# Mamba-2 branch of a hybrid layer: groups re-timed by a slot, first weights loaded a stage earlier, first convolution tap on ScalarE

**Profiler page.** One profiled execution on the slowest core, in us unless ns is written; L12 is line 12 of the kernel. 1 busy time (PEld: TensorE's weight loads), 2 busy tenths in 40 slices (PEclk: granted clock), 3 DMA queues, 4 the chain that ended last, 5 costly groups with the idle time before them and its releaser, 6 DMA issues.

```text
span 2613.3 us, 37545 instructions; the slowest of 8 cores (2584.7 to 2613.3 us)
## 1 busy us (share of the span) xinstructions
PE 2048.6 (78%) x11496; PEld 1005.0 (38%) x11496; DVE 1374.8 (53%) x1891; ACT 1072.6 (41%) x1886; POOL 575.7 (22%) x616
## 2 busy tenths in 40 slices
PE   7729989989896368778687786768778574999996
PEld 7614444444444123333233333333333231444442
DVE  0262545555553367767576776867767570111125
ACT  0123445353532245545455464544546342232213
POOL 0002333333331031121312213121221310001225
PEclk9759999999986788878787797978888677999999
DMA  5372104040100401111110111101110017356232
GB/s 157 112 170 33 19 20 56 21 57 21 29 21 21 61 9 22 22 18 19 16 25 15 24 19 18 19 15 25 19 22 11 8 24 211 66 123 158 58 145 113
DMA packets 161921, 131.84 MB, mean 50 GB/s; under 512 B 40210, under 2 KB 152850, under 8 KB 161299
## 3 DMA queue, kind: packets, MB, share of 16 engines
q1 hardware_dynamic: 93090, 97.86, 11.9%
q0 software_dynamic: 68640, 31.59, 10.8%
HBM read 134.27 MB, written 26.74 MB: 62 GB/s over the span
## 4 chain that ended last, share of the span: by engine, by line
PE 53%; DVE 17%; issue 13%; ACT 8%; DMA 4%; POOL 2%; POOLq 2%; DVEq 1%; SPq 1%; ACTq 0%
PE ps_all L1628 7%; PE ps_all L1073 7%; PE ps_all L379 6%; PE ps_all L368 4%; PE ps_all L1620 4%; PE ps_all L1082 4%; PE ps_all L195 3%; DVE s_acc L1363 3%; PE ps_all L1097 3%; PE ps_all L1095 2%; DVE s_Ms L1373 2%; POOLq L129 2%; DVE s_gi L1382 2%; PE ps_all L401 1%; DMA s_wst<-w_ret_o 1%
## 5 line engine op out<-in xcount | busy, mean ns | idle before, releaser
L1073 PE MATMUL ps_all<-s_hT,s_wxS 128*128 128x512 bf16 (+1 forms) x1216 | 320.9, 419 | 109.0 <-DVE s_Sf L1438 47.3
L1363 DVE SCALAR_TENSOR_TENSOR s_acc<-s_raw,s_vecs,s_acc 128x2308 f32<-128x2308 f32 (+1 forms) x128 | 328.0, 2563 | 7.5
L379 PE MATMUL ps_all<-s_wR,s_hT 128*128 128x512 bf16 x1088 | 258.7, 390 | 12.1 <-ACT s_Gs L543 11.8
L1628 PE MATMUL ps_all<-s_yB,s_wo 128*128 128x512 bf16 x1024 | 234.0, 382 | 22.6 <-ACT s_wo L1653 22.6
L1073 PEld LDWEIGHTS ps_all<-s_hT,s_wxS 128*128 128x128 bf16 x1216 | 124.2, 110 | 254.3 <-issue 168.8
L1248 ACT ACTIVATE s_raw<-ps_all 128x512 f32<-128x512 f32 (+1 forms) x152 | 85.2, 561 | 308.1 <-PE ps_all L1073 305.1
L1373 DVE TENSOR_TENSOR s_Ms<-ps_all,s_Dec 128x1024 bf16<-128x1024 f32 x128 | 156.1, 1219 | 81.0 <-PE ps_all L1108 52.1
L1502 POOL TENSOR_TENSOR s_xwf<-s_XB,s_wall 128x256 bf16<-128x256 bf16 x136 | 103.8, 764 | 410.5 <-PE ps_all L1180 409.9
L1502 POOL TENSOR_TENSOR s_xwb<-s_XB,s_wall 128x256 bf16<-128x256 bf16 x136 | 118.7, 883 | 281.2 <-ACT s_XB L1290 149.6
L1082 PE MATMUL ps_all<-s_hT,s_wzS 128*128 128x512 bf16 x512 | 137.2, 429 | 49.4 <-ACT s_szT L1267 41.6
L379 PEld LDWEIGHTS ps_all<-s_wR,s_hT 128*128 128x128 bf16 x1088 | 106.4, 100 | 139.1 <-issue 42.6
(11 more groups left out here) (208 smaller groups left out, 3856.5 us busy)
## 6 DMA issues: line engine op xcount, KB each, us to landing
s_wst<-w_mod SPq DMA_DIRECT2D x12, 1024.0 KB, 5.2
s_xt<-x SPq DMA_DIRECT2D x16, 512.0 KB, 4.2
s_wR<-w_in POOLq DMA_DIRECT2D x8, 1024.0 KB, 13.1
yrT_scr<-s_yT SPq DMA_DIRECT2D x32, 256.0 KB, 2.4
...
```

What stands on the lines that cost most here:

```text
L379: ins = pe.matmul(ps, lhsT=hT[:, kc, tt * 128:(tt + 1) * 128], rhs=wR[2 if kind == "v" else 3][:, kc, :], start=(kc == 0), stop=(kc == 7))
L1073: ins = pe.matmul(ps[:, 0:w], lhsT=wx[k % 2][:, kc, :], rhs=hT[:, kc, t0:t0 + w], start=(kc == 0), stop=(kc == 7))
L1363: dve.scalar_tensor_tensor(out=acc[:, u:2308], in0=raw[k % 2][:, u + kk:2308 + kk], scalar=wk, in1=acc[:, u:2308], op0=ALU.mult, op1=ALU.a ...
L1628: ins = pe.matmul(bank(u % 2), lhsT=wo[n % 2][:, kc, f * 128:(f + 1) * 128], rhs=yB[:, tb, kc, :], start=(kc == 0), stop=(kc == 15))
```

**Timings so far.**

| | us |
|---|---|
| median of 3 runs | 2615.11 |
| lowest, highest | 2610.62, 2617.4 |
| the profiled execution, its own time | 2614.35 |
| span of its slowest core (core 7) | 2613.3 |
| spans of its 8 cores | 2584.7 to 2613.3 |
| mean granted TensorE clock of its cores | 0.861 to 0.877 |

**Reference program.**

```python
h = rmsnorm(x) * (1 + scale) + shift
q, k, v, g, z, xbc, dt, gt = split(h @ w_in)
xbc = silu(dwconv_centred(xbc, ssd_conv_w) + ssd_conv_b)      # 5 taps, 4096 channels
xs, bm, cm = split(xbc)                                       # 2048, 1024, 1024
a[d] = softplus(dt + bias)[d] * A[d]; v[d] = xs * dt[d]       # d = forward, backward
# per group: chunkwise scan, forward (with the diagonal) and backward (without)
y = intra(cm, bm, v, a) + inter(cm, states)
s_new = exp(a_sum) * s + bm^T (exp(a_sum - a) * v)
ys = (y + D * xs) * silu(z)                                   # z: gate projection
ys = ys * rsqrt(mean(ys * ys over the group)) * ssd_norm_w
```

**Change tried.**

1. `wx` and `wz` move from `stage_s` to a stack that lives from the end of `stage_r`, and the first three weight loads are issued by GpSimd in `stage_p`, behind that of `wdt`.
2. A convolution's first tap is made by ScalarE (`first_tap`, `acc = w0 * raw`, Identity with a scale per partition), right behind the Silu of the convolution before; VectorE starts with tap 1.
3. Slots: gate units in every fourth slot (c = 3, 7, 11, 15), none after slot 15; the last projection blocks one slot earlier; a forward state four chunks ahead instead of three; `root` in odd slots and `finish` a slot or more behind it; the scores between the two gate units; `conv` on ScalarE ahead of the gate and the square, right behind the state copy.
4. Recurrence: uses banks 4 and 5 instead of 0 and 1, `Sb32` has four buffers instead of two; its first two steps are issued ahead of the gate units of slot 15, `exponents(g, 0)` ahead of it and `exponents(g, 1)` within it; `finish` 6 and 7 stand within it; GpSimd makes `dD` (two buffers, its own scratch tile) in slot 6 and loads `wz` at step 12.

The same operations are done on the same data: 32 first taps change engine, nothing else is added or left out. Cut to its core:

```diff
@@ stage_p, on_pool
                 pool.dma_start(out=wdt[:], in_=w_in_v[:, :, 12288:12352]).then_inc(*ct.slot("wdt", 0, 0))
+                pool.dma_start(out=wx[0][:], in_=w_in_v[:, :, 8192 + 16 * 128:8192 + 17 * 128]).then_inc(*ct.slot("ws", 0, 0, 0))
+                pool.dma_start(out=wx[1][:], in_=w_in_v[:, :, 8192:8320]).then_inc(*ct.slot("ws", 1, 0, 1))
+                pool.dma_start(out=wz[:], in_=w_in_v[:, :, 6144:6400]).then_inc(*ct.slot("ws", 2, 0, 4))
@@ stage_s, slot_units
-                    out = [("p", g, k, b) for b in ((0, 1), (2,), (3,), (4,))[j]]
+                    out = [("p", g, k, b) for b in ((0, 1), (2,), (3, 4), ())[j]]
...
-                if c in (7, 11, 15):
-                    out += [("z", g, (c - 7) // 4, 0), ("z", g, (c - 7) // 4, 1)]
+                if c % 4 == 3:
+                    out += [("z", g, c // 4, 0), ("z", g, c // 4, 1)]
@@ on_pe, a slot
-                            if c < 14:
-                                fwd_state(G, c + 3)
-                            if c >= 2 and c % 2 == 0:
-                                squares(G, c // 2 - 1)
                             outputs(G, c)
-                        for u in slot_units(G + 1, c):
+                            if c >= 4 and c % 4 == 0:
+                                fwd_state(G, c + 3)
+                        new = slot_units(G + 1, c)
+                        for u in new:
...
+                        if G >= 0:
+                            if c >= 2 and c % 2 == 0:
+                                squares(G, c // 2 - 1)
+                            if c < 14 and (c % 4 != 3 or G == 7):
+                                scores(G, c + 2)
+                            if c < 13 and c % 4 != 3:
+                                fwd_state(G, c + 4)
+                        if c == 15 and G < 7:
+                            back_state(G + 1, 0)
+                            back_state(G + 1, 1)
+                        for u in new:
+                            if u[0] == "z":
                                 z_unit(u)
-                        if G >= 0 and c < 14:
-                            scores(G, c + 2)
-                    if G < 7:
-                        z_unit(("z", G + 1, 3, 0))
-                        z_unit(("z", G + 1, 3, 1))
+                                if u[3] == 0 and G >= 0 and c < 14:
+                                    scores(G, c + 2)
@@ on_act
+                def first_tap(g, k):
+                    w0 = vecs[:, V_CONVW + chan(g, k):V_CONVW + chan(g, k) + 1]
+                    u = 0 if k < 3 else 260
+                    act.wait_ge(*ct.at("raw", g, k, len(nblocks(k)) - 1))
+                    if k > 0:
+                        act.wait_ge(*ct.at("conv", g, k - 1))
+                    elif g > 0:
+                        act.wait_ge(*ct.at("conv", g - 1, 3))
+                    act.activation(out=acc[:, u:2308], in_=raw[k % 2][:, u:2308], func=AF.Identity, scale=w0).then_inc(*ct.step("tap0", g, k))
...
-                            if c >= 2 and c % 2 == 0:
-                                root(G, c // 2 - 1)
+                            if c >= 3 and c % 2 == 1:
+                                root(G, (c - 3) // 2)
+                            if c < 14:
+                                fwd_copy(G, c + 2)
+                        if c % 4 == 3 and G < 7:
+                            conv(G + 1, c // 4)
+                            if c < 15:
+                                first_tap(G + 1, c // 4 + 1)
@@ on_dve
-                        dve.tensor_scalar(out=acc[:, u:2308], in0=raw[k % 2][:, u:2308], scalar1=wk, scalar2=None, op0=ALU.mult).then_inc(*ct.step("tap", g, k, 0))
...
+                    if kk == 1:
+                        dve.wait_ge(*ct.at("tap0", g, k))
...
-                            if c < 14:
+                            if j == 0 and c >= 4:
                                 fwd_update(G, c + 3)
-                            if c >= 2 and c % 2 == 0:
-                                finish(G, c // 2 - 1)
+                            if c >= 4 and c % 2 == 0:
+                                finish(G, c // 2 - 2)
...
+                        if G >= 0 and c < 13 and j < 3:
+                            fwd_update(G, c + 4)
```

More of the change, by code:

```diff
@@ L940, in stage_s @@
             Sf_st = [sb("Sf_st%d" % i, [128, 256], BF16, ph) for i in range(2)]
-            Sb32 = [sb("Sb32_%d" % i, [128, 256], F32, ph) for i in range(2)]
+            Sb32 = [sb("Sb32_%d" % i, [128, 256], F32, ph) for i in range(4)]
             Sf32 = [sb("Sf32_%d" % i, [128, 256], F32, ph) for i in range(2)]
@@ L961, in stage_s @@
             onesb = sb("onesb", [128, 128], BF16, ph)
-            dD = sb("dD", [128, 2, 4, 128], BF16, ph)
+            dD = [sb("dD%d" % i, [128, 2, 4, 128], BF16, ph) for i in range(2)]
+            dDt = sb("dDt", [128, 4, 128], F32, ph)
             epsc = sb("epsc", [128, 1], F32, ph)
@@ L1171, in back_state @@
                     elif g > 0:
-                        pe.wait_ge(*ct.at("Dec", g - 1, 15, s))
+                        pe.wait_ge(*ct.at("gi" if s == 0 else "Ms", g - 1, 15))
                     pe.wait_ge(*ct.at("xwb", g, s))
-                    pe.matmul(bank(s % 2)[:, 0:256], lhsT=XB[g % 2][:, bwd_tiles[s], 256:384], rhs=xwb[s % 4][:], start=True, stop=True).then_inc(*ct.step("bmm", g, s))
+                    pe.matmul(bbank(s)[:, 0:256], lhsT=XB[g % 2][:, bwd_tiles[s], 256:384], rhs=xwb[s % 4][:], start=True, stop=True).then_inc(*ct.step("bmm", g, s))
                 def fwd_state(g, t):
@@ L1221, in on_pe @@
                     exponents(g, 0)
+                    for s in range(17):
+                        if s >= 2:
+                            back_state(g, s)
+                        if s in fwd_steps:
+                            fwd_state(g, fwd_steps.index(s))
+                        if s == 8 and G >= 0:
+                            squares(G, 7)
+                        if s in raw_steps and g < 7:
+                            project(("p", g + 1, 0, raw_steps.index(s)))
+                        if s == 9:
+                            exponents(g, 1)
                     scores(g, 0)
                     inter(g, 0)
-                    exponents(g, 1)
                     scores(g, 1)
@@ L1294, in back_copy @@
                     act.wait_ge(*ct.at("badd", g, s))
-                    act.activation(out=Sb_st[:, 16 - s, :], in_=Sb32[s % 2][:], func=AF.Copy).then_inc(*ct.step("Scopy", g, s))
+                    act.activation(out=Sb_st[:, 16 - s, :], in_=Sb32[s % 4][:], func=AF.Copy).then_inc(*ct.step("Scopy", g, s))
                 def fwd_copy(g, c):
@@ L1533, in on_pool @@
                             weights(G + 2, c // 4 - 2)
-                        if c == 2 and G >= 0:
-                            weights(G + 1, 4)
                     if G == 7:
@@ L1751, in emit_program @@
                 wall = sb("wall", [128, 2, 18, 32], F32, mid)
+                wz = sb("wzS", [128, 8, 256], BF16, mid)
+                wx = [sb("wxS%d" % i, [128, 8, 128], BF16, mid) for i in range(2)]
                 ecs = sb("ecs", [128, 16, 2, 32], F32, mid)
```

175 lines of the change are left out of this document (79 added, 96 removed).

**Predicted.** No engine is full; VectorE is nearest, TensorE next, and the two stop each other. Savings 20.5 + 5 + 138.6 + 4 = 168 us, against 2614.35, gave 2446 us; range 2375 to 2525.

**Effect.** New time over old: 0.9446, so faster.

The changed kernel takes 2467 us, 0.9446 of the time before (95% interval 0.9423 to 0.9469): some 145 us less, where 168 were forecast. The 2467 is the middle of 2465.8 and 2468.7; a third execution took 2472.0 and would make it 2469. In some executions, of every kernel, the cores of one die run slower at a lower clock: all times here are medians of the others, and the one trace from such an execution, that of "root in the same slot", is read on a core of the undisturbed die.

What follows compares the result with a forecast made beforehand.

Steps and rivals of the forecast that it cites:

- The group: Each of seven groups between the eight recurrences: 155.75 - 40.8 + 21, about 136 us, so -19.8 each, -138.6 in all.
- (a): Block's last slot: the forward state's bank waits for ScalarE's table load, Silu, first tap, gate copy; VectorE waits 2.2 us.
- (b): Behind that: ScalarE's second gate copy, square, table load, decays, bank copies delay the next forward state, 1 us or so.
- What comes back: Waits the new order brings back in each group: +21 us, taken as 5 to 33, the least certain term.
- (e): TensorE's half-clock stretches, no longer all hidden in stalls: three or four longer projection blocks a group, 5 us.
- (c): Two projection blocks in a block's third slot: 1 us.
- (d): After slot 15 the forward state waits for Silu and gate copy; small waits end the recurrence: 3.5 us together.
- 1: Rival: all waits go and VectorE alone sets the group at 118 us, 2320 us in all; chance 0.07.
- rival 3: TensorE's clock is granted less when denser, 0.81: +8 us a group, 2502 us; chance 0.11.
- 4: Rival: TensorE falls to half clock for most of a group, mean 0.55, 2729 us; chance 0.04.
- 5: Rival: no change, stalls only move or a removed wait returns in the recurrence, 2600 to 2620 us; chance 0.03.
- Rival 2: ScalarE's Silu, first tap, gate and decays set every block at 30 us; bounded at 2508 us; chance 0.12.

Runs made afterwards that it cites:

- root in the same slot: The changed kernel with root, square sum and `ysT` of pairs 0 to 6 back in the slot right behind the pair: 2503 us, 0.959 of before.

**Why the prediction was right or wrong.**

**Weights in preparation, -20.5:** right, 20 measured with the loads moved alone.

**The first group's preparation, -5:** 78.0 to 75.3 us on core 0, -2.7. The gain without the tap is -7.5, as worked out (70.5); the tap's price, put at 2.5 for three, was 4.8 for four. Ahead of the first convolution, which the sum left out, VectorE's second tap starts 1.6 us later after the first matmul than with its own first tap; in the three places behind, it starts 0.8, 2.0 and 0.8 us later, where the difference of the durations gave 0.8.

**The group, -19.8:** the total was near, -16.1, 139.6 for 136, but one step in it failed: "First tap on ScalarE: -5.6 us of VectorE a group", together with the sentence that ScalarE's tap matters only where it stands in the chain. Under (a) the prediction itself charged 2.2 us a block for that chain, and never set the two against each other; they nearly cancel (5.6 to 6.6). The runs show +6.5: re-timing alone takes the group from 155.7 to 133.1, -22.6, and the tap gives 6.5 back. (a)'s chain was well sized: up to that `Sf` VectorE waited 1.51 + 1.07 = 2.6 us. The rest of the price stood in (b), put at 1 us: behind the tap stand also the table load, decays and bank copies, and the waits there came to 2.5 us in the block shown (2.24, and 0.27 before the gating), 1.5 and 2.9 in the other two.

By the Trainium skill, in ScalarE: Activation LUTs, section Rules for kernel authors, multiplications belong on VectorE. The runs agree here, 2419 against 2467, though I had set the rule aside; on the kernel before, the move cost 0.2% only.

**`ysT`, -22.9:** the waits went as forecast, but they are not additive. Put back by parts they are worth 3 us a group each, although 9.6 and 7.9 us of waits return.

**What comes back, 21:** idle time was close (31.6 us a group, forecast 29.9), in part by luck. Of the six groups before, beside the earlier trace rows:

```profile
L1433 DVE TENSOR_TENSOR s_Tf<-s_Sf,s_ET 128x256 f32<-128x256 f32 x96 | 44.2, 460 | 0.0
L1422 DVE TENSOR_TENSOR s_Sb<-s_Tb,ps_all 128x256 f32<-128x256 f32 x96 | 40.5, 422 | 22.8 <-DVE s_Tb L1417 13.2 <-PE ps_all L1174 9.7
L1438 DVE TENSOR_TENSOR s_Sf<-s_Tf,ps_all 128x256 f32<-128x256 f32 x96 | 40.4, 421 | 17.4 <-DVE s_Tf L1433 17.1 <-PE ps_all L1180 0.3
```

`Sf` went from 2.9 to 11.8 us a group, 8.9 more where (a) and (b) had 9.6, and `Sb` in the recurrence from 3.8 to 10.0, 6.2 more where (e) had 5 (that half clock is its cause was not tested by itself). But `gi` has 6.6 and the gating 2.0, where (a) to (e) have some tenths at most; 5.2 of `gi`'s stand without the tap too, so they come from the new order. That (c) and (d), 6.5 at other places, made up for most of these is luck. VectorE's busy time is 108.8, not 106.1. The price was worked out with the durations of before, and the tap, `Tf` and `ysT` became longer (2614 for 2561, 542 for 460, 786 for 688 ns).

**The last group, -4:** from the last first copy to the end, 548.2 to 547.4 us on core 0 and 553.7 to 544.3 on core 7; over the eight cores 0.2 to 10.2 less, 5.6 in the mean, with `stage_o` in it. Too uneven to tell.

**The rivals:** VectorE still idles 31.6 us a group, so 1 is out; no wait of 14 us came back and the clock rose (0.83 to 0.86 over six groups), so 3, 4 and 5 are out. (What rival 3 quotes from the Trainium skill stands in TensorE: Matmul & The Clock Gate, section Seeing it yourself. The stretch that it sets beside it holds for two cores only: from 700 to 800 us cores 6 and 7 have 0.81, the other six 0.97 to 1.00.) Rival 2's mechanism, ScalarE's chain on the path in every block, is what the runs show; its time (2508) did not come, since the 28 taps it adds were partly in the forecast already.
